# Seven block products in place of eight for every other weight chunk of the second MLP's up projection, quarters 1 to 3

**Trace summary.** One profiled execution on the slowest core, in us unless ns is written; L12 is line 12 of the kernel. 1 busy time (PEld: TensorE's weight loads), 2 busy tenths in 40 slices (PEclk: granted clock), 3 DMA queues, 4 the chain that ended last, 5 costly groups with the idle time before them and its releaser, 6 DMA issues.

```text
span 2087.8 us, 23169 instructions
## 1 busy us (share of the span) xinstructions
PE 2028.6 (97%) x8907; PEld 1640.5 (79%) x8907; DVE 1283.5 (61%) x1313; ACT 1038.6 (50%) x1369; POOL 112.9 (5%) x215
## 2 busy tenths in 40 slices
PE   3999899999999999999999999999999999999998
PEld 1777568888888888887788888888888888888887
DVE  7989877666665555557556656655555555554555
ACT  3333435445444544554666755555444544544544
POOL 0000012001101100100100100000000000000000
PEclk9899999999999999999999999999999999999999
DMA  9999998768766656754556555556665665656663
GB/s 399 410 378 373 350 355 280 284 230 287 266 227 198 223 187 201 222 197 161 181 181 203 182 173 170 182 182 208 217 200 182 238 200 182 238 197 194 208 216 120
DMA packets 225782, 484.39 MB, mean 232 GB/s; under 512 B 17648, under 2 KB 32432, under 8 KB 216848
## 3 DMA queue, kind: packets, MB, share of 16 engines
q1 hardware_dynamic: 217552, 469.56, 66.0%
q0 software_dynamic: 6960, 9.97, 1.7%
q10 hardware_dynamic: 1168, 3.46, 0.4%
HBM read 459.84 MB, written 2.10 MB: 221 GB/s over the span
## 4 chain that ended last, share of the span: by engine, by line
PE 89%; DMA 6%; DVE 4%; ACT 1%; issue 0%; ACTq 0%; DVEq 0%
PE ps L544 27%; PE ps L545 27%; PE ps L546 27%; DMA raw<-in_fnet_w 3%; DMA raw<-in_w_mlp_in 2%; DVE w_low L1409 2%; PE ps L709 2%; DMA raw<-in_w_mod 1%; DVE scr L1421 1%; DVE scr L1436 1%; ACT w_high L986 1%; PE ps L733 1%; PE ps L735 1%; PE ps L599 1%; PE ps L616 0%; PE ps L640 0%
## 5 line engine op out<-in xcount | busy, mean ns | idle before, releaser
L1409 DVE TENSOR_TENSOR w_low<-raw,w_high 128x1024 fp32r<-128x1024 f32 x672 | 818.3, 1222 | 682.0 <-ACT w_high L986 681.9
L986 ACT ACTIVATE w_high<-raw 128x1024 fp32r<-128x1024 f32 x672 | 707.4, 1058 | 875.2 <-PE ps L546 767.8
L544 PE MATMUL ps<-w_high,h_both 128*128 128x512 f32 x1536 | 605.9, 394 | 9.5 <-DVE w_low L1409 7.8
L546 PE MATMUL ps<-w_high,h_both 128*128 128x512 f32 x1536 | 599.3, 390 | 0.0
L545 PE MATMUL ps<-w_low,h_both 128*128 128x512 f32 x1536 | 599.3, 390 | 0.0
L544 PE MATMUL ps<-w_high,u_high 128*128 128x512 f32 x1152 | 449.5, 390 | 0.7 <-DVE u_low L1895 0.7
L546 PE MATMUL ps<-w_high,u_low 128*128 128x512 f32 x1152 | 448.3, 389 | 0.0
L545 PE MATMUL ps<-w_low,u_high 128*128 128x512 f32 x1152 | 448.2, 389 | 0.0
L544 PEld LDWEIGHTS ps<-w_high,h_both 128*128 128x128 f32 x1536 | 289.2, 188 | 75.2 <-DVE w_low L1409 8.5
L546 PEld LDWEIGHTS ps<-w_high,h_both 128*128 128x128 f32 x1536 | 289.1, 188 | 60.7
L545 PEld LDWEIGHTS ps<-w_low,h_both 128*128 128x128 f32 x1536 | 289.3, 188 | 60.2 <-issue 1.4
(11 more groups left out here) (195 smaller groups left out, 893.1 us busy)
## 6 DMA issues: line engine op xcount, KB each, us to landing
raw<-in_w_mod SPq DMA_DIRECT2D x96, 1024.0 KB, 7.5
raw<-in_w_mlp_in SPq DMA_DIRECT2D x64, 1024.0 KB, 5.8
raw<-in_w_mlp_out SPq DMA_DIRECT2D x64, 1024.0 KB, 5.2
raw<-in_w_up SPq DMA_DIRECT2D x64, 1024.0 KB, 5.6
raw<-in_w_down SPq DMA_DIRECT2D x64, 1024.0 KB, 5.1
raw<-in_w_in SPq DMA_DIRECT2D x48, 1024.0 KB, 5.1
raw<-in_fnet_w SPq DMA_DIRECT2D x16, 1024.0 KB, 7.3
raw<-in_w_out SPq DMA_DIRECT2D x16, 1024.0 KB, 5.1
```

Source lines behind the costliest of these rows:

```text
L544: eng.matmul(dst, ah, wh, start=(k == 0), stop=False)
L546: last = eng.matmul(dst, al, wh, start=False, stop=(k == KT - 1))
L986: eng.activation(w_high[:, h % LEAD, :], raw[:, slot, (h % 2) * 2 * CW:(h % 2 + 1) * 2 * CW], ACT.Copy).then_inc(high_ready, 1)
L1409: eng.tensor_tensor(w_low[:, h % LEAD, :], raw[:, slot, piece], w_high[:, h % LEAD, :].bitcast(f32), ALU.subtract).then_inc(raw_used if h ...
```

**Old kernel.**

| | before |
|---|---|
| median of 3 runs | 2092.01 us |
| lowest, highest run | 2089.69, 2092.39 us |
| span of the profiled execution (one execution apart, no time of its own is listed) | 2087.8 us |
| PE busy | 2028.6 us (97%), 8907 matmuls |
| DVE busy | 1283.5 us (61%) |
| ACT busy | 1038.6 us (50%) |
| chain that ended last | PE 89%, DMA 6%, DVE 4%, ACT 1% |

**Computes.**

```python
h2 = rmsnorm(x, g_mlp)                                     # 256 x 2048
u = jax.nn.relu(jnp.einsum('bsd,df->bsf', h2, w_up))       # w_up: 2048 x 8192
x = x + jnp.einsum('bsf,fd->bsd', u * u, w_down)           # w_down: 8192 x 2048
return rmsnorm(x, g_final)
```

**Change tried.** In quarters 1 to 3 the up projection is done in two units of 1024 columns. A load now takes 256 rows by 1024 columns: 2 x 2 blocks of 128 x 512. With the two token tiles that is a 2 x 2 by 2 x 2 block product. Of the eight chunks of a unit every other one is multiplied by Strassen's scheme (the variant of Winograd) in seven block products, the others in eight. Each block product is three matmuls as before. For a chunk with seven products four sums of its weight blocks are made by DVE in `grow` (three instructions), and the blocks and sums are split by ACT and DVE in four parts of 2, 2, 2 and 1 blocks, where a chunk of eight is split in two parts of 2. The four sums of token tiles are made once, during quarter 0, and split into `combos`. The products of a unit gather in eight PSUM banks instead of four, and behind a unit ACT copies one bank and DVE makes eight additions of 128 x 512 (`combine`) to get the four results; relu and square then read these from SBUF, where before relu read its tile straight from PSUM. The down projection keeps its products and gets another order of output columns.

```diff
+SEVEN, EIGHT, DOWN = range(3)
+PAIRS = HALVES // 2
+UNIT = PAIRS * 6
+UP_SLOTS = 2 * UNIT
+FAST_SLOTS = [(kind, part) for _ in range(2 * PAIRS) for kind, parts in ((SEVEN, 4), (EIGHT, 2)) for part in range(parts)]
+FAST_SLOTS += [(DOWN, part) for _ in range(4 * NC) for part in range(2)]
+SLOTS_ALL = len(FAST_SLOTS)
+FAST_OUT = [(0, 0), (0, 1), (1, 0), (1, 1), (0, 2), (1, 2), (0, 3), (1, 3)] + [(c, j) for c in (2, 3) for j in range(4)]
+FAST_DOWN = [(NC + c, 2 * j + part) for c, j in FAST_OUT for part in range(2)]
+SUMS_BEFORE = [UNIT * u + 6 * k for u in range(2) for k in range(PAIRS)] + [SLOTS_ALL]
+COMBOS_AT = 24
+COPY_AT = [UNIT * u + UNIT - 6 for u in range(2)]
+RELU_AT = {23: 0, 26: 1, 47: 2, 50: 3}
+TURN_AT = {25: 0, 31: 1, 49: 2, 53: 3}
+TAKE_AT = {30: 0, 36: 1, 52: 2, 56: 3}
+FAST_EXCHANGES = {13: 0, 15: 1, 21: 2, 23: 3}
+FAST_AFTER = {UP_SLOTS + y - 4 * HALVES: c for y, c in AFTER.items()}
...
+            def fast_chunk(q, ch):
+                if ch < 2 * HALVES:
+                    u, m = divmod(ch, HALVES)
+                    load(w_up[bass.ds(2 * m * P, 2 * P), bass.ds(q * D + 2 * u * CW, 2 * CW)]
+                         .rearrange("(k p) n -> p k n", p=P), 2)
+                else:
+                    c, j = FAST_OUT[ch - 2 * HALVES]
+                    chunk(w_down, q * D + j * 4 * P, c * CW)
...
+            def weight_part(last):
+                slot = t.c["half"] % LEAD
+                if last:
+                    t.add("raw")
+                    eng.wait_ge(raw_used, t.used())
+                else:
+                    t.add("chunk")
+                    eng.wait_ge(low_first, t.c["chunk"])
+                t.add("half")
+                return slot
+            def three(bank, a_high, a_low, slot, block, start, stop):
+                wh, wl = (part[:, slot, block * CW:(block + 1) * CW] for part in (w_high, w_low))
+                dst = ps[:, bank, :]
+                eng.matmul(dst, a_high, wh, start=start, stop=False)
+                eng.matmul(dst, a_high, wl, start=False, stop=False)
+                return eng.matmul(dst, a_low, wh, start=False, stop=stop)
...
+            def seven_products(k, before):
+                first, last = k == 0, k == PAIRS - 1
+                sums = [(combos[:, 0, n, k, :], combos[:, 1, n, k, :]) for n in range(4)]
+                k1, k2 = 4 * k, 4 * k + 1
+                slot = weight_part(False)
+                before(0)
+                three(4, *token_tile(k1, 0), slot, 0, first, last)
+                three(0, *token_tile(k2, 0), slot, 1, first, False).then_inc(half_used, 1)
+                slot = weight_part(False)
+                three(5, *sums[0], slot, 0, first, last)
+                three(7, *sums[2], slot, 1, first, last).then_inc(half_used, 1)
+                slot = weight_part(False)
+                before(1)
+                three(6, *sums[1], slot, 0, first, last)
+                three(1, *token_tile(k2, 1), slot, 1, first, False).then_inc(half_used, 1)
+                slot = weight_part(True)
+                before(2)
+                three(2, *sums[3], slot, 0, first, False).then_inc(half_used, 1)
+            def eight_products(k, before):
+                last = k == PAIRS - 1
+                for n in range(2):
+                    slot = weight_part(n == 1)
+                    if n:
+                        before(3)
+                    for tt in range(TT):
+                        for kk in range(2):
+                            ins = three(2 * n + tt, *token_tile(4 * k + 2 + kk, tt), slot, kk,
+                                        k == 0 and n == tt == 1 and kk == 0, last and kk == 1)
+                    ins.then_inc(half_used, 1)
+            def fast_mlp(end):
+                for u in range(2):
+                    def before(n):
+                        if u == 0 and n in (0, 2):
+                            eng.wait_ge(summed, t.c["summed"] - (n == 0))
+                        elif u:
+                            eng.wait_ge(combined, t.c["combined"] - 3 + n)
+                    for k in range(PAIRS):
+                        seven_products(k, before if k == 0 else lambda n: None)
+                        eight_products(k, before if k == 0 else lambda n: None)
+                    t.add("combined", 8)
+                for d, (c, hh) in enumerate(FAST_DOWN[:32 - LEAD if end else 32]):
+                    if hh == 0 and c < NC + 2:
+                        eng.wait_ge(combined, t.c["combined"] - 2 * (c == NC))
+                    elif hh == 0:
+                        eng.wait_ge(summed, t.c["summed"] + c - NC - 1)
+                    if c == NC and hh % 2 == 0:
+                        eng.wait_ge(t_low, t.c["t"] + hh + 2)
+                    half(2 * (c % 2), hh, u_high, u_low)
+                if end:
+                    end_by_token(2 * ((NC - 1) % 2))
+                t.add("up", NC)
+                t.add("summed", NC)
+                t.add("t", 2 * NC)
...
-            for q in range(QUARTERS):
-                mlp(end=q == QUARTERS - 1, turn_end=q == 0)
+            mlp(turn_end=True)
+            eng.wait_ge(combos_low, 1)
+            for q in range(1, QUARTERS):
...
+            def fast_high(n):
+                kind, part = FAST_SLOTS[n % SLOTS_ALL]
+                h = t.c["high"]
+                slot = t.c["raw"] % RAW
+                if part == 0:
+                    eng.wait_ge(raw_loaded[slot], t.arrived())
+                eng.wait_ge(half_used, t.at("high", 1 - LEAD))
+                if kind == SEVEN and part in (1, 2):
+                    eng.wait_ge(sums_ready, t.at("sums", 2 * part - 1))
+                    source = weight_sums(2 * part - 2, 2 * part)
+                else:
+                    source = raw_blocks(slot, kind, part)
+                eng.activation(ring(w_high, h % LEAD, 1 if part == 3 else 2), source, ACT.Copy).then_inc(high_ready, 1)
+                t.add("high")
+                if kind == SEVEN and part == 2:
+                    t.add("sums", 3)
+                if part == (3 if kind == SEVEN else 1):
+                    t.add("raw")
...
+            def copy_first(i):
+                eng.wait_ge(half_used, t.at("done", i + 1))
+                eng.wait_ge(t_blocks, t.at("up", 0))
+                eng.activation(hidden[:, 0, :], ps[:, 4, :], ACT.Copy).then_inc(first_copied, 1)
+                t.add("copied")
+            def relu_square(c):
+                t.add("up")
+                here = (hidden, hidden_odd)[c % 2]
+                t.add("combined", 6 if c % 2 == 0 else 2)
+                eng.wait_ge(combined, t.at("combined", 0))
+                for tt in range(TT):
+                    last = eng.activation(here[:, tt, :], here[:, tt, :], ACT.Relu, scale=rstd[:, tt:tt + 1])
+                last.then_inc(up_taken, 1)
+                eng.wait_ge(up_taken, t.at("up", 0))
+                eng.activation(here, here, ACT.Square).then_inc(up_ready, 1)
+            def fast_body(target, end=False):
+                for i in range(SLOTS_ALL - LEAD if end else SLOTS_ALL):
+                    fast_high(i + LEAD)
+                    if i in COPY_AT:
+                        copy_first(i)
+                    if i in RELU_AT:
+                        relu_square(RELU_AT[i])
+                    if i in TAKE_AT:
+                        take_exchanged(TAKE_AT[i], t.at("moved", 0))
+                    if i >= UP_SLOTS:
+                        c, hh = FAST_DOWN[i - UP_SLOTS]
+                        if hh == 7:
+                            t.add("summed")
+                            eng.wait_ge(half_used, t.at("done", i + 1))
+                            step_squares(target, c - NC, t.at("summed", 0))
+                t.add("done", SLOTS_ALL)
+                t.add("moved", MOVED)
...
+            def fast_low(n):
+                kind, part = FAST_SLOTS[n % SLOTS_ALL]
+                h = t.c["low"]
+                slot = t.c["raw"] % RAW
+                count = 1 if part == 3 else 2
+                summed_here = kind == SEVEN and part in (1, 2)
+                source = weight_sums(2 * part - 2, 2 * part) if summed_here else raw_blocks(slot, kind, part)
+                last = part == (3 if kind == SEVEN else 1)
+                eng.wait_ge(high_ready, t.at("low", 1))
+                eng.tensor_tensor(ring(w_low, h % LEAD, count), source, ring(w_high, h % LEAD, count).bitcast(f32),
+                                  ALU.subtract).then_inc(raw_used if last else low_first, 1)
+                t.add("low")
+                if last:
+                    t.add("raw")
+            def sum_weights():
+                slot = (t.c["raw"] + 1) % RAW
+                b = raw[:, slot, :].rearrange("p (b n) -> p b n", b=4)
+                eng.wait_ge(raw_loaded[slot], t.arrived(1))
+                eng.wait_ge(raw_used, t.used())
+                eng.tensor_tensor(weight_sums(0, 2), raw_blocks(slot, EIGHT, 1), b[:, 0:2, :], ALU.subtract)\
```

(151 more changed lines are left out.)

6 lines of the change are left out of this document (2 added, 4 removed).

**Forecast.** PE bounded the kernel, with DVE becoming the limit in the up projection: waits of 11.4 us a quarter against 5.4 removed, 6 us more a quarter, 18 in all, giving 2109 us, range 2095 to 2122.

**After the run.** Change in run time: +4.3%.

The kernel after took 2177.93 us (median of 4 runs, 2176.83 to 2181.53), the kernel before 2090.85 us beside it: 87.1 us slower, ratio 1.0429, 95% interval 1.0414 to 1.0444. 2109 us had been forecast.

A forecast was written before the change was run, and what follows sets the result against it.

The forecast's parts named there:

- What is removed: PE, 24 chunks: three matmuls fewer in each, 72 x 0.226 = 16.3 us, all on the path, 5.4 us a quarter.
- DVE becomes the limit of the up projection: Up projection: DVE has 92 us of work a quarter where PE has 82; waits of 11.4 us a quarter.
- a pair of chunks: First unit: weight sums stand between the two splits of a chunk of eight, so each pair lacks about 0.3 us.
- the additions behind the first unit: Between units: four additions precede the next unit's split and its first product awaits the fifth; about 3.6 us lost.
- those ahead of the down projection: Before the down projection: a wait of 1.7 us a quarter.
- the rest of the second unit: Second unit of the up projection, with turns and takes: 5 us lost a quarter.
- ACT (about 55% busy) and the loads keep up: ACT and the loads: both keep up, ACT about 55% busy; no waits given for them.
- The other side: DVE runs ahead through the down projection's slack, PE loses only about 4 us a quarter: 2088 us; faster 0.08, within 0.2% 0.08.

**Why the prediction was wrong.**

The forecast was 2109 us, 2095 to 2122: PE would save 16.3 us and wait longer than that for DVE. Measured were 2177.9 us, 87.1 above the kernel before. The main cause of these 87.1 us is the exchange that turns the hidden tiles. For it 16 DMAs move the blocks of a tile between partitions, and ACT then splits what has landed; that instruction is the take. Since the change ACT reaches the take 1.5 to 6.4 us behind the start of the DMAs, which need 10.0 us to issue and 1.3 more to land. ACT was held twelve times, 85.4 us in all, and could not split weights meanwhile. PE's gaps at these takes are 61.5 us, and about 14 of the 15.8 us that it lost at half clock stand behind such gaps. With the DMAs issued by two queues and the takes moved later in the lists, and every product, split and sum of the change kept, the kernel took 2107.4 us instead of 2177.9, and the loss fell from 87.1 to 18.6 us.

Point by point:

- **What is removed: right.** 72 matmuls at 0.2265 us, 16.3 us, all of it on the path. PE's records fell by exactly 72, and PE's gaps and slow matmuls less 16.3 give 87.2 us against 87.1 measured. (18 us on the 2092.0 of the kernel before would be 2110; the forecast said 2109.)
- **DVE becomes the limit of the up projection (92 us of work a quarter against PE's 82, waits of 11.4 us a quarter): right in kind, and close in total partly by luck.** With the exchange out of the way the kernel lost 35.6 us in three quarters, 11.9 a quarter, and ended 18.6 us above the kernel before, where the forecast said 18. In detail: a pair of chunks lasts 10.52 us where PE needs 10.19, 0.33 lost against 0.3 forecast; the additions behind the first unit cost 2.6 us against 3.6, those ahead of the down projection 2.2 against 1.7, and the rest of the second unit 2.7 against 5. In return 1.6 us at the start of the first unit and 1.5 us of half clock a quarter had not been in the sum. With, in addition, each weight sum cut to 8 of its 512 columns, the kernel took 2088.5 us against 2086.3 before, so 16.4 of the 18.6 us go with the sums.
- **"ACT (about 55% busy) and the loads keep up": the step that failed, in its half on ACT.** The loads of weights did keep up: no wait for them stands in the totals from 1560 to 2160 us. ACT did not. A share of busy time says how much an engine has to do, not where its list stops for somebody else. The forecast looked at how long ACT's work is (it was 50% busy in the end), counted the turns and takes only as 5.5 us of DVE's work a quarter, and never compared the place of a take with the time that an exchange needs, so the 61.5 us of gaps at the takes had no term in its sum. Both were to be had from the kernel before: 10.02 us of DMA issue, and a take 12.6 us behind the start of the issue, about 1 us more than it needs. The change put the take three to five slots behind the turn, where six half chunks had lain between the end of a tile and its take, and most slots of the up projection are shorter than the 2.72 us of a half chunk.
- **What a gap costs beyond itself: not in the sum.** After many gaps of 2.6 us and more PE's matmuls started 0.427 us apart instead of 0.2265, with a granted clock of 0.66 to 0.71 over stretches of 10 us: 15.8 us in all. The kernel before had none of it in this part.
- **The two causes are not independent.** With the sums cut to 8 of 512 columns and the exchange as it was, the kernel took 2150.0 us, 61.2 above the kernel before instead of 87.1, though ACT's waits for the exchange were nearly the same (81.8 against 85.4 us): after each take in the up projection DVE had the sums to make before the split for which PE stood. So the exchange is worth 68.5 us beside whole sums and 59.0 beside short ones, the sums 25.9 us with the exchange as it was and 16.4 with it out of the way. In either order the exchange is the larger by far.
- **The other side (2088 us, if DVE ran ahead through the down projection)** did not come. Even with the exchange out of the way the kernel was 0.95% slower (interval 0.75 to 1.15%).

What stays open: with the exchange out of the way and the sums cut short, PE's gaps and slow matmuls (14.5 us) are less than the matmuls removed (16.3 us), but the median of ten runs was still 2.2 us above the kernel before, an interval that just takes in no difference. The trace, of its fastest execution, does not show those few microseconds. The kernel with short sums and the exchange as it was ran once, and four runs of the kernel with the exchange out of the way spread over 8 us, so single microseconds of these shares are not shown. Whether another order of DVE's list, with the sums and additions placed otherwise, would bring the whole change below the kernel before was not tried.

**What to carry to other kernels.**

A distance counted in loop steps is a time only as long as the steps keep their length: when a change shortens or splits the steps, take each wait that stands a fixed number of steps behind its cause, and compare the new time between them with what a trace shows the cause to need. An engine that is half idle can still be the one that stops all others, if its list waits in order for a DMA and it also feeds the limit. And when an algorithm saves one in eight products on an engine at 100%, count what the sums cost on the engine beside it: here, with the exchange out of the way, PE still lost 35.6 us, 21 of which went with the weight sums, where 16.3 us were saved.

**What the runs showed of the hardware.**

- Sixteen small DMAs from SP's queue took 10.04 us to issue, 0.63 us each, and eight took 4.99 us; eight on GpSimd's queue beside them took 3.91 us. So the number of DMAs in a queue set how long the issue took. From issue to landing the median of one was 1.9 us on SP's queue in the kernel before. With the exchange shared it was 2.7 to 3.2 us on SP's queue and 2.7 to 3.0 us on GpSimd's, over the three kernels that shared it. The Trainium skill, "DMA: Bandwidth & Descriptors", part "Anatomy of one DMA — SWDGE (gpsimd) path", gives about 2.0 us as the fixed cost of one DMA on GpSimd's path; the traces with both queues at work are somewhat above it.
- In the kernel after PE came back from its gaps at different levels of its clock. From the gap of 7.7 us at 1826 us it came back with starts 0.427 us apart, at 1.2 GHz, for 4.4 us; from the gap of 1.15 us at 1867 us it came back with 0.2265 us from the second matmul on. After 2.6 us without a matmul at 1804 us it began at full clock and went to the lower level 0.8 us later, for seven matmuls; after the same gap at 1601 and at 2008 us it stayed at full clock.
